# Moving each group's first projection ahead of the branch products of the group before

**Trace summary.** One profiled execution on the slowest core, in us unless ns is written; L12 is line 12 of the kernel. 1 busy time (PEld: TensorE's weight loads), 2 busy tenths in 40 slices (PEclk: granted clock), 3 DMA queues, 4 the chain that ended last, 5 costly groups with the idle time before them and its releaser, 6 DMA issues. The chain is left out here.

```text
span 2024.5 us, 25626 instructions
## 1 busy us (share of the span) xinstructions
PE 1867.4 (92%) x8941; PEld 1233.7 (61%) x8941; DVE 924.2 (46%) x1153; ACT 520.2 (26%) x946; POOL 496.0 (24%) x477
## 2 busy tenths in 40 slices
PE   4779989999998999889999999896899999999993
PEld 1368768877876887668788888686433333333331
DVE  1546655674568366737623132644423323333233
ACT  2323422441244134313311111311011111111112
POOL 0011720261046005400000000100344444434441
PEclk7989999999999999989999999897799999999997
DMA  8722312222132213221122221544999999799995
GB/s 338 265 86 68 102 48 63 78 84 76 43 94 60 73 52 108 71 98 42 52 74 64 61 73 31 178 148 144 419 408 373 395 400 395 274 389 396 401 381 177
DMA packets 176957, 358.31 MB, mean 177 GB/s; under 512 B 16916, under 2 KB 100580, under 8 KB 173796
## 3 DMA queue, kind: packets, MB, share of 16 engines
q1 hardware_dynamic: 153572, 304.15, 40.4%
q0 software_dynamic: 14064, 28.77, 5.2%
q10 hardware_dynamic: 9232, 24.14, 3.8%
HBM read 335.21 MB, written 29.90 MB: 180 GB/s over the span
## 5 line engine op out<-in xcount | busy, mean ns | idle before, releaser
L104 PE MATMUL p_pair<-p_hT_hi,p_w_hi 128*128 128x512 f32 x1024 | 416.0, 406 | 21.2 <-POOL p_w_lo L562 18.5
L105 PE MATMUL p_pair<-p_hT_lo,p_w_hi 128*128 128x512 f32 x1024 | 400.8, 391 | 0.0
L106 PE MATMUL p_pair<-p_hT_hi,p_w_lo 128*128 128x512 f32 x1024 | 400.6, 391 | 0.0
L1831 PE MATMUL p_up<-p_ring,p_xT 128*64 128x512 f32 x1504 | 334.6, 597 | 0.7 <-ACT p_xT L1732 0.7
L104 PEld LDWEIGHTS p_pair<-p_hT_hi,p_w_hi 128*128 128x128 f32 x1024 | 193.5, 189 | 70.0 <-issue 31.8
L1831 PEld LDWEIGHTS p_up<-p_ring,p_xT 128*64 128x64 f32 x1504 | 104.3, 137 | 197.6 <-issue 196.5
L105 PEld LDWEIGHTS p_pair<-p_hT_lo,p_w_hi 128*128 128x128 f32 x1024 | 193.6, 189 | 44.5 <-issue 6.7
L106 PEld LDWEIGHTS p_pair<-p_hT_hi,p_w_lo 128*128 128x128 f32 x1024 | 193.4, 189 | 41.5
L1842 PE MATMUL p_y<-p_w,p_sT 128*64 128x512 f32 x768 | 175.4, 598 | 1.0 <-ACT p_sT L1740 1.0
L1775 DVE SCALAR_TENSOR_TENSOR p_th<-p_th,p_up 128x256 f32<-128x256 f32 x47 | 19.8, 421 | 335.2 <-ACT p_th L1736 335.2
L1784 DVE COPY p_w<-p_ring 128x1024 f32<-128x1024 f32 x188 | 130.7, 695 | 37.3 <-PE p_y L1842 37.1
(11 more groups left out here) (328 smaller groups left out, 2679.5 us busy)
## 6 DMA issues: line engine op xcount, KB each, us to landing
p_ring<-in_w SPq DMA_DIRECT2D x384, 512.0 KB, 15.2
p_raw<-in_w_in SPq DMA_DIRECT2D x64, 512.0 KB, 3.9
p_ada<-in_ada_w SPq DMA_DIRECT2D x24, 1024.0 KB, 7.3
p_seg<-acs_rows ACTq DMA_DIRECT2D x32, 512.0 KB, 4.4
p_x<-in_x SPq DMA_DIRECT2D x16, 512.0 KB, 10.6
p_raw<-in_w_branch_ssd SPq DMA_DIRECT2D x16, 512.0 KB, 3.4
p_exp_l<-exp_rows ACTq DMA_DIRECT2D x56, 128.0 KB, 3.0
acc_ssd<-p_acc SPq DMA_DIRECT2D x8, 512.0 KB, 2.6
```

The lines of the kernel that those rows point to most:

```text
L104: pe.matmul(out, hi, rhs_hi, start=start, stop=False)
L105: pe.matmul(out, hi, rhs_lo, start=False, stop=False)
L106: return pe.matmul(out, lo, rhs_hi, start=False, stop=stop)
L1831: mm = pe.matmul(ps_up[h * BLOCK:(h + 1) * BLOCK].rearrange("t (m n) -> t m n", m=2), xT[:, k % 4, k // 4], w[:, :, h], start=(k == 0), st ...
```

**Starting point.**

- median of 3: 2028.39 us (2021.49 to 2028.71)
- the profiled execution: 2026.14 us, its span 2024.5 us
- TensorE busy (PE): 1867.4 us, 92%
- VectorE busy (DVE): 924.2 us, 46%
- ScalarE busy (ACT): 520.2 us, 26%
- GpSimd busy (POOL): 496.0 us, 24%
- TensorE busy, 94 to 112 us: 0.12 us, granted clock 0.58
- TensorE busy, 112 to 275 us: 154.99 us, granted clock 0.97

**Task.**

```python
h = rmsnorm(x, norm1_g[l]) * (1.0 + sc1) + sh1
...
proj = h @ w_in
...
xbc = jax.nn.silu(causal_dwconv(xbc, conv_w, conv_b))
...
y = ssd_chunked(xs * dt[..., None], dt * A, Bm, Cm) + d_skip.astype(jnp.float32)[:, None] * xs
y = y.reshape(b, s, SSD_INNER) * jax.nn.silu(z.astype(jnp.float32))
...
u = g_pool * (y_pool @ w_branch_pool) + g_ssd * (y_ssd @ w_branch_ssd)
```

**Change tried.** A group's first projection gets the two PSUM banks of the scan's outputs (`ps_yd`, `ps_yo`), which are kept across both stages. Group 0's is made at the end of the opening stage, from weights loaded and split there (`w_lo` on GpSimd); those of groups 1 to 3 are made in the group before, between the last z projection and the branch products. The loops run over three groups, and the last group is written out after them. The weight tiles of the branch products move on by one in the order of tiles and slots. In the opening stage `mod_add(1)` goes ahead of `small_g`, and the store of `small` ahead of those of `exp`.

```diff
@@ phase_start
+                if n == ADA_TILES - 4:
+                    for i in range(2):
+                        sp.dma_start(w_first["first_raw"][:, i], a["w_in"][0, :, COL_X + i * P:COL_X + (i + 1) * P]
+                                     .rearrange("(k p) n -> p k n", p=P)).then_inc(first_in[i], 16)
...
+            sp.wait_ge(by_group, 2)
+            sp.dma_start(dram["small"], small_g[:]).then_inc(rows_out, 16)
             sp.wait_ge(exp_rows_made, 1)
...
-            sp.wait_ge(by_group, 2)
-            sp.dma_start(dram["small"], small_g[:]).then_inc(rows_out, 16)
             sp.wait_ge(mod_made, PARTS)
...
+            for i in range(2):
+                pool.wait_ge(first_hi_made, i + 1)
+                pool.tensor_tensor(w_first["first_lo"][:, i], w_first["first_raw"][:, i],
+                                   w_first["first_hi"][:, i].bitcast(F32), ALU.subtract).then_inc(first_lo_made, 1)
...
+            for i in range(2):
+                act.wait_ge(first_in[i], 16)
+                act.activation(w_first["first_hi"][:, i], w_first["first_raw"][:, i], ACT.Copy).then_inc(first_hi_made, 1)
...
+            mod_add(1)
             dve.wait_ge(dec_made, 2)
...
-            mod_add(1)
...
+            pe.wait_ge(first_lo_made, 1)
+            pe.wait_ge(mod_made, 1)
+            for b, out in enumerate((ps_cols, ps_ada[1])):
+                for k in range(KT):
+                    half = slice(b * HALF, (b + 1) * HALF)
+                    mm = product(pe, out[:], w_first["first_hi"][:, 0, k, :], w_first["first_lo"][:, 0, k, :],
+                                 hT_hi[:, k, half], hT_lo[:, k, half], k == 0, k == KT - 1)
+            mm.then_inc(first_done, 1)
@@ phase_ssd
+        def proj_out(i):
+
+            return (ps_yd, ps_yo) if i % NPROJ == 0 else pair[i % 2]
+
+        def branch_tile(m, last):
+
+            return NPROJ + m + (0 if last else 1)
...
                 lo(NPROJ + 1)
+                if not last:
+                    lo(branch_tile(1, last))
...
-                for i in range(NXBC + 1):
+                for i in range(1, NXBC + 1):
                     begin(i)
-                    if i < 2:
-                        pe.wait_ge(br_read, g * NBR + i + 1)
+                    if i == 1:
+                        pe.wait_ge(br_read, g * NBR + BR_CREDIT)
...
-                begin(NPROJ)
+                if not last:
+                    begin(NPROJ)
+                    pe.wait_ge(yT_made, g * TT + TT)
+                    pe.wait_ge(y_made, g * (TT - 1) + TT - 1 + Y_CREDIT)
+                    steps(NPROJ, 0, 2 * KT)
+
+                begin(branch_tile(0, last))
                 pe.wait_ge(proj_read, g * (2 * NPROJ) + 2 * NPROJ)
                 for k in range(NX):
                     pe.wait_ge(yl_made, g * NX + k + 1)
...
+            with pe.Fori(0, LAST) as g:
+                group(g, False)
+            group(LAST, True)
```

More of the change, by code:

```diff
@@ L127, in __init__, with phase_start @@
         self.end = sb.at
-def phase_start(nc, kept, a, dram):
+def phase_start(nc, kept, a, dram, ps_first):
     sb = Arena(nc, "p0", kept.end)
@@ L135, in phase_start @@
     hT_lo = sb("hT_lo", [P, KT, T], F32R)
+    x_at = sb.at
     x = sb("x", [P, TT, D])
+    w_first = {n: sb(n, [P, 2, KT, P], t) for n, t in (("first_raw", F32), ("first_hi", F32R), ("first_lo", F32R))}
     ADA = 4
@@ L170, in phase_start @@
                                                   ("raw", "mag", "ex", "u", "ln_u", "um1", "is0", "a_dt", "dif"))
-    acs_rows = sb("acs_rows", [HEADS, T])
-    exp_rows = sb("exp_rows", [HEADS, T])
-    raw_rows = sb("raw_rows", [HEADS, T])
+    acs_rows, exp_rows, raw_rows = (sb(n, [HEADS, T], at=x_at + i * T * 4)
+                                    for i, n in enumerate(("acs_rows", "exp_rows", "raw_rows")))
     with ExitStack() as ctx:
@@ L180, in phase_start @@
         ps = lambda n: ctx.enter_context(nc.psum_tensor("p0_" + n, [P, HALF], F32))
-        ps_cols = ps("cols")
-        ps_ada = [ps("ada0"), ps("ada1")]
+        ps_cols = ps_first[0]
+        ps_ada = [ps("ada0"), ps_first[1]]
         ps_t = [[ps("t00"), ps("t01")], [ps("t10"), ps("t11")]]
@@ L202, in phase_start @@
         by_group = sem("by_group")
+        first_in = [sem(f"first_in{i}") for i in range(2)]
+        first_hi_made, first_lo_made, first_done = sem("first_hi_made"), sem("first_lo_made"), sem("first_done")
         dve_seq = sem("dve_seq")
@@ L454, in _, with phase_ssd @@
                 ada_step(n)
-    return hT_hi, hT_lo
-def phase_ssd(nc, kept, a, dram, hT_hi, hT_lo):
+            pe.wait_ge(first_lo_made, 1)
[6 more added lines that the diff above has]
+            mm.then_inc(first_done, 1)
+    return hT_hi, hT_lo, w_first
+def phase_ssd(nc, kept, a, dram, hT_hi, hT_lo, w_first, ps_first):
     sb = Arena(nc, "p2", kept.end + 2 * KT * T * 4)
@@ L463, in phase_ssd @@
     RAW = 2
-    raw = sb("raw", [P, RAW, KT, P])
-    w_hi = sb("w_hi", [P, RAW, KT, P], F32R)
-    w_lo = sb("w_lo", [P, RAW, KT, P], F32R)
+    raw, w_hi, w_lo = (w_first[n] for n in ("first_raw", "first_hi", "first_lo"))
+    sb.at += 3 * RAW * KT * P * 4
     NX = INNER // GROUPS // P
@@ L490, in phase_ssd @@
         ps = lambda n: ctx.enter_context(nc.psum_tensor("p2_" + n, [P, HALF], F32))
+        ps_yd, ps_yo = ps_first
         pair = [[ps("pair00"), ps("pair01")], [ps("pair10"), ps("pair11")]]
-        ps_x, ps_cb, ps_yd, ps_yo = ps("x"), ps("cb"), ps("yd"), ps("yo")
+        ps_x, ps_cb = ps("x"), ps("cb")
         w_in = [sem(f"w_in{i}") for i in range(RAW)]
         seg_in = [sem(f"seg_in{i}") for i in range(2)]
-        hi_made, lo_made, lo0_made = sem("hi_made"), sem("lo_made"), sem("lo0_made")
+        hi_made, lo_made = sem("hi_made"), sem("lo_made")
         proj_done, br_done, proj_read, br_read = sem("proj_done"), sem("br_done"), sem("proj_read"), sem("br_read")
@@ L507, in phase_ssd @@
         blk = ctx.enter_context(nc.Block())
-        W_CREDIT = RAW
+        FIRST = RAW
+        LAST = GROUPS - 1
         USED_CREDIT = 2 * NBR
@@ L522, in phase_ssd @@
         z_ready[0] = [(0, 0), (0, 1)]
+        def proj_out(i):
+            return (ps_yd, ps_yo) if i % NPROJ == 0 else pair[i % 2]
+        def branch_tile(m, last):
+            return NPROJ + m + (0 if last else 1)
         @blk.sync
         def _(sp):
[L526 to L534, removed]
-                                 src).then_inc(w_in[i % RAW], 16)
[L536 to L540, removed]
-                for m in range(NBR // 2):
-                    load(NPROJ + m, a["w_branch_ssd"][0, bass.ds(g * (NX * P), NX * P), 2 * m * P:(2 * m + 2) * P]
-                         .rearrange("(k p) n -> p k n", p=P))
@@ new lines, in group, with load, of_in, cols @@
+            def group(g, last):
+                def load(i, src, by=KT):
+                    sp.wait_ge(lo_made, g * NW + i - RAW + 1)
+                    sp.dma_start(raw[:, i % RAW].rearrange("p k n -> p (k n)").rearrange("p (k n) -> p k n", k=by),
+                                 src).then_inc(w_in[i % RAW], 16)
+                def of_in(i, col):
+                    load(i, a["w_in"][0, :, col].rearrange("(k p) n -> p k n", p=P))
+                def cols(first, at):
+                    return slice(first + at, first + at + P) if last else bass.ds(sp.snap(at + first), P)
+                wide, narrow = g * (NX * P), g * P
+                for i in range(RAW, NX):
+                    of_in(i, cols(COL_X + i * P, wide))
+                of_in(NX, cols(COL_B, narrow))
+                of_in(NX + 1, cols(COL_C, narrow))
+                for j in range(NX):
+                    of_in(NXBC + j, cols(COL_Z + j * P, wide))
+                if not last:
+                    of_in(NPROJ, cols(COL_X + NX * P, wide))
+                for m in range(NBR // 2):
+                    rows = slice(g * (NX * P), (g + 1) * (NX * P)) if last else bass.ds(g * (NX * P), NX * P)
+                    load(branch_tile(m, last), a["w_branch_ssd"][0, rows, 2 * m * P:(2 * m + 2) * P]
+                         .rearrange("(k p) n -> p k n", p=P), by=NX)
+                if not last:
+                    of_in(NW + 1, cols(COL_X + NX * P + P, wide))
@@ L544, in _ @@
+            with sp.Fori(0, LAST) as g:
+                group(g, False)
+            group(LAST, True)
             for n in range(NBR):
@@ L557, in _, with group @@
             pool.wait_ge(acc_zeroed, 3)
-            with pool.Fori(0, GROUPS) as g:
+            def group(g):
                 pool.dma_start(gs[:], dram["small"][:, bass.ds(g, 1)].rearrange("p g (a t) h -> p (g a) t h", t=TT)).then_inc(gs_in, 16)
-                pool.wait_ge(hi_made, g * NW + 1)
-                pool.tensor_tensor(w_lo[:, 0], raw[:, 0], w_hi[:, 0].bitcast(F32), ALU.subtract).then_inc(lo0_made, 1)
                 def add_skip(c):
@@ L597, in _, with group @@
                     pool.tensor_tensor(kept.sq_acc[:], kept.sq_acc[:], xcT[:, j, :], ALU.add).then_inc(sq_added, 1)
```

(64 more changed lines are left out.)

**After the run.** Change in run time: -0.3%.

| | before | after |
|---|---|---|
| median | 2025.18 us (6 runs, 2021.49 to 2028.71) | 2019.18 us (6 runs, 2017.78 to 2021.21) |
| span of the profiled execution | 2024.5 us | 2017.1 us |

The ratio is 0.997, with a 95% interval of 0.996 to 0.998: the kernel is faster by 6 us, 0.3%. The 2028.39 us shown ahead of the prediction was the median of the first three of the six runs before.

The account below looks back on a forecast made before the run. Through the opening and SSD groups, TensorE's order of work was taken to bound the kernel. From 2028.4 us, minus 18 in the opening plus 4 in the groups, came 2014 us, 8 times in 10 between 2005 and 2022.

Parts of the forecast that it names:

- a case that had got 0.27: Whole kernel: the time stays within 0.5% of before; chance 0.27, against 0.70 for faster and 0.03 for slower.
- the same terms: Whole kernel: 18 us gained in the opening and 4 us lost in the groups, applied to 2028.4 us.
- The hole in the opening: Opening, 94.1 to 112.6 us: TensorE stands still 18.45 us; one projection of 48 matmuls, 11 us, goes there.
- The end of the opening stage: Opening: TensorE waits only for the stage's end, so tile 1 starts near 106 instead of 123.6, gaining 17.5 us.
- The 2 us put on the reordered stores: Opening's end: exp's eight stores follow a table waiting for the last mod sum, moving the stage's end about 2 us later.
- slow matmuls after the long idle: Opening: counting these raises the gain from 17.5 us to about 18.
- Little won in the groups: Groups: the early projection replaces yl waits with a w_lo idle of 7.6 us; 1.3 us lost a group, 4 in all.
- as long as the waits it replaces: Groups: TensorE's 7.6 us idle for w_lo equals the replaced yl waits, put at 6.3 us a group.
- The slow matmuls after the idle: Groups, behind TensorE's wait for w_lo: they cost about 2 us, eating into a 1.7 us gain.
- The new wait at a group's turn: Group's turn: a new wait of about 1 us for the last branch sum.
- The strongest way to the slow side: Opening's last tiles and stores delayed 8 us by the extra megabyte, each group losing 4 us; end near 2030 us.

**Why the prediction was right and where it missed.**

**What the kernel gained and lost.** The prediction was 2014 us, between 2005 and 2022, with 0.70 on faster by over 0.5%. The time was 2019.18 us, a ratio of 0.997 (0.996 to 0.998): inside the range and faster, but by 0.3%, a case that had got 0.27. The main cause of the small gain is that the change wins 12.8 us of lead in the opening and gives 5.5 us of it back in the groups. With the opening's part alone the kernel took 2012.29 us (0.9936), 7 us less than with both. The groups' part loses because the branch products' first `w_lo` stays at the end of VectorE's order: made before the second `yl` instead, the kernel took 1986.99 us (0.9811).

The forecast drop was 14 us and the measured one 6. The sum started from 2028.4 us, the median of three runs before, where six gave 2025.18; from there the same terms make 2011 us. So 3 us of the nearness of 2014 to 2019 are luck.

**The hole in the opening: right in kind.** The prediction read 18.45 us in which TensorE stood still and put one projection of 11 us into it. The projection runs there, 48 matmuls from 99.85 to about 111 us, and the next projection, tile 1, finds its weights ready.

**The end of the opening stage: the step that failed.** The prediction said: "So tile 1 starts near 106 instead of 112.6 + 11 = 123.6, a gain of 17.5 us". It took the projection to start when the old hole did, at 94.1 us, and only the stores to move the stage's end. The projection started at 99.85 us, the next stage began 11.7 us behind that, and tile 1 started at 112.11 us, 6.1 us late.

Of this, 3.7 us come from GpSimd's two subtractions for the early weights. These 4.82 us ran beside VectorE's small operations on the way to `a_dt`; two of them took 2.11 and 2.44 us instead of 0.42. With the subtractions moved out of the way the chain was 3.7 us shorter, TensorE waited 3.9 instead of 7.6 us for it, and the kernel took 2012.83 us. The prediction gave this work of GpSimd no cost and no reason for that.

Another 1.8 us come from a later start of the chain, which varies from run to run: its reciprocal, one of those operations, started at 84.08 us with the change and at 82.24 before, but at 80.19 to 83.50 us in four other kernels whose chain is the same up to there. The one profile of the changed kernel is a late one.

The 2 us put on the reordered stores came in their issue, 1.7 us, but with the old order of the stores put back (2016.91 us in all) the next stage still began 11.7 us behind the projection's start, since the projection then ended last. One term missed the other way: slow matmuls after the long idle were put at 0.5 us, but before the change the first 12 took 5.1 us from 112.57 us where 12 at full pace take 2.7, a cost of 2.4 us that the change removed. The lead was 13.8 us at tile 1 (112.11 against 125.87 us) and 12.8 us at the first scan output, against 18 in the forecast.

**Little won in the groups: right, and a little too small.** The prediction said that the projection would run and TensorE would then idle 7.6 us for the `w_lo` that VectorE makes after the last `yl`. It idled 7.87 us, and about as long in each of three groups. That was called as long as the waits it replaces, but these were 6.4 us a group (19.2 us in three). It counted 1.3 us lost a group; the groups lost 1.5, 2.3 and 1.8 us. In two kernels with the same code in the groups, one with GpSimd's subtractions moved and one with the old order of the stores, the three groups together lost 7.5 and 6.9 us; what makes this vary is open.

The slow matmuls after the idle were expected to cost 2 us: 12 matmuls took 5.0 us from 258.94 us, where 12 at the 0.233 us of the others take 2.8 us, a cost of 2.2 us; before, 8 of them took 3.5 us, a cost of 1.7. The granted clock over 251 to 272 us fell from 0.92 to 0.76, a mean of its two levels of 1.2 and 2.4 GHz; with the idle time removed it was 1.00. By the Trainium skill, "TensorE: Matmul & The Clock Gate", section "What's actually happening", the engine drops to the lower level when it has not been busy; the traces agree. The new wait at a group's turn, put at 1 us, was 0.8.

**What the prediction did not count.** The last group, written out behind the loop, came out 1.5 us shorter than before (116.7 instead of 118.2 us from its first scan output to the next stage's sums), and 116.6 to 117.2 us in the four other kernels, which all have it written out. No run separates why. The strongest way to the slow side, late tiles through the extra megabyte of weights, did not come: TensorE's waits for `ada` were 22.5 us after 21.4, and 20.5 to 23.9 us in the four other kernels.

**What to carry to other kernels.**

Putting work ahead of a wait hides it only if what comes behind has nothing else to wait for. Here the moved projection covered the waits for `yl`, but the branch products then waited for a weight tile that VectorE prepared last, and moving that one subtraction in VectorE's order was worth 32 us. So after moving a block on one engine, list what every other engine must have made by then, in its own order. And work given to an idle GpSimd is not free for that reason: look at what VectorE does beside it.

**What the runs showed of the hardware.**

VectorE and GpSimd looked as if they took turns rather than shared. A VectorE `tensor_tensor` of 0.42 us started 0.5 us behind a GpSimd subtraction of 2.34 us and took 2.11 us; the next took 2.44 us, about as long as the second subtraction (2.52); the third, with GpSimd done, 0.42. With the GpSimd work elsewhere the first two took 0.42 us as well. The Trainium skill, "SBUF — State Buffer", section "SBUF: two separate sides", describes this as an exclusive lock on a pair of ports, held for a whole instruction. Durations and ends agree with it in this case. A short operation pays most for its length: five to six times it here, where `yl`, 1.27 us alone, took about 3.4 beside GpSimd's sums of squares.
